# Gates one pair ahead and small work moved to ScalarE in a hybrid attention, recurrence and expert layer

## The diff under test

For B, six of the seven token-major projection blocks (before: five) come ahead of the turns of the heads, and VectorE rotates the heads earlier, in tile 0's routing. Still for B, the gates of output blocks 0 and 1 are computed between the last projection block and the turning of the softmax weights, and the gates of each next pair ahead of the branches of a pair; the order of the weights in the ring follows. For both fronts, these operations leave VectorE for ScalarE: the forget gates and `KH` (folded into the logarithm's scale and bias), the softmax sums (accumulated by the exponentials), the squares and their sums in the RMS norm, and the norm's weight (a scale of the copy of the turned `recT`). The row plan has new numbers.

```diff
-TOK_EARLY = 5
+TOK_EARLY = {"a": 5, "b": 6}
+MIX_ORDER = {"a": [...],
+             "b": [(0, False), (1, False), (2, False), (3, False), (0, True), (4, False), (5, False), (2, True),
+                   (6, False), (7, False), (4, True), (6, True)]}
-EARLY_ROWS, PAIR_ROWS, HALF_ROWS = 192, 10, 10
+EARLY_ROWS, PAIR_ROWS, HALF_ROWS = 176, 11, 11
-AT_CUM, AT_SOFT, AT_HGRN, AT_SOFT2, AT_CAUSAL, AT_STATE, AT_REC, AT_MIX, PAIR_STEP = 44, 50, 52, 56, 64, 68, 76, 90, 16
-ODD_STEP, AT_OUT, OUT_STEP, HGRN_STEP, STATE_STEP = 5, 148, 2, 3, 2
+AT_CUM, AT_SOFT, AT_HGRN, AT_SOFT2, AT_CAUSAL, AT_STATE, AT_REC, AT_MIX = 44, 52, 53, 54, 70, 71, 76, (90, 104, 118, 124)
+ODD_STEP, AT_OUT, OUT_STEP, HGRN_STEP, STATE_STEP = (5, 5, 5, 3), 131, 2, 1, 1
-FG_HEAD, ROPE_HEAD = 4, 6
+ROPE_HEAD = 4
-GELU_M = 5
+GELU_M = 7
@@ TensorE
+                def gates(m):
...
+                    if F is B:
+                        if m < 2:
+                            pe.wait_ge(F.score_out, F.nc)
+                        elif m >= 4:
+                            pe.wait_ge(F.gate_ready, 2 * (m - 1))
+                    b = gate_bank(F, m)
...
+                if F is B:
+                    gates(0)
+                    gates(1)
...
+                ahead = 0 if F is A else 2
                 for m in range(0, KC, 2):
-                    gates(m)
-                    gates(m + 1)
+                    for g in (m + ahead, m + ahead + 1):
+                        if g < KC:
+                            gates(g)
@@ ScalarE
+                act.wait_ge(bounds_ready, 1)
+                act.wait_ge(F.proj_out, HH)
                 for h in range(HH):
-                    act.wait_ge(F.fg_ready, h + 1)
-                    fn(F.HF[:, h, :], F.HF[:, h, :], ACT.Ln).then_inc(F.hgrn_ln, 1)
+                    fn(F.KH[:, h, :], F.HF[:, h, :], ACT.Identity, scale=nomlb[:, h:h + 1],
+                       bias=omlb[:, h:h + 1]).then_inc(F.fg_ready, 1)
+                act.wait_ge(F.fg_ready, HH)
+                for h in range(HH):
+                    fn(F.HF[:, h, :], F.HF[:, h, :], ACT.Ln, scale=omlb[:, h:h + 1],
+                       bias=lbv[:, h:h + 1]).then_inc(F.hgrn_ln, 1)
...
-                        last = fn(F.SC[:, c, j, :], F.SC[:, c, j, :], ACT.Exp, bias=F.mx[:, c, j:j + 1])
+                        last = fn(F.SC[:, c, j, :], F.SC[:, c, j, :], ACT.Exp, bias=F.mx[:, c, j:j + 1],
+                                  accum_out=F.den[:, c, j:j + 1])
...
+                if F is B:
+                    for c in range(F.nc // 2):
+                        scale_soft(c)
+                    for k in range(F.tok_early, N_TOK):
+                        copy_tok(k)
+                    sigmoids(0)
+                    for c in range(F.nc // 2, F.nc):
+                        scale_soft(c)
+                    sigmoids(1)
...
+                    for h in range(HH):
+                        fn(F.osq[:, h, :], bank[:, 2 + t % 2, h * DV:(h + 1) * DV], ACT.Square,
+                           accum_out=F.rms[:, t, h:h + 1]).then_inc(F.ms_ready, 1)
@@ VectorE
-                    steps(lambda: v.tensor_reduce(F.den[:, cs, :], F.SC[:, cs, :, :], AX_X, ALU.add))
...
-                gate = F.tok[:, :, G0:G0 + HH * DV].rearrange("p t (h e) -> p t h e", h=HH)
-                steps(lambda: v.tensor_tensor(gate, gate, normg[:, :].unsqueeze(1).unsqueeze(1).to_broadcast([P, nt, HH, DV]),
-                                              ALU.mult))
...
-                    steps(lambda: v.tensor_tensor(F.osq, F.otok[:, t, :, :], F.otok[:, t, :, :], ALU.mult))
-                    steps(lambda: v.tensor_reduce(F.rms[:, t, :], F.osq, AX_X, ALU.add))
...
-                if h == FG_HEAD:
-                    forget_gates(B)
```

More of the change, by code:

```diff
@@ L59, with mix_item @@
 AHEAD_BANK = (3, 6)
+def mix_item(m, branch):
+    return I_MIX + 3 * (m // 2) + (2 if branch else m % 2)
+MIX_ORDER = {"a": [(m, k) for p in range(0, KC, 2) for m, k in ((p, False), (p + 1, False), (p, True))],
+             "b": [(0, False), (1, False), (2, False), (3, False), (0, True), (4, False), (5, False), (2, True),
+                   (6, False), (7, False), (4, True), (6, True)]}
 SLOTS = 8
@@ L122, in at_mix @@
 def at_mix(m):
-    return AT_MIX + PAIR_STEP * (m // 2) + ODD_STEP * (m % 2)
-assert at_mix(GELU_M) <= NE < at_mix(GELU_M + 1)
+    return AT_MIX[m // 2] + ODD_STEP[m // 2] * (m % 2)
+assert at_mix(GELU_M) <= NE < AT_OUT and GELU_M == KC - 1
 PI2_A = 6.28125
@@ L141, in __init__ @@
         self.n, self.nc = nt * P, 2 * nt
+        self.tok_early = TOK_EARLY[name]
+        self.order = list(range(I_MIX)) + [mix_item(*z) for z in MIX_ORDER[name]] + list(range(I_OUT, ITEMS))
         self.xT_in = sem(f"{name}_xT_in")
@@ L274, in build @@
         omlb = sb("omlb", [P, HH])
+        nomlb = sb("nomlb", [P, HH])
+        eps = sb("eps", [P, 1])
         ang = small[:, 0:32].rearrange("p (t k) -> p t k", t=T)
@@ L305, in build @@
         setup_done = sem("setup_done")
+        bounds_ready = sem("bounds_ready")
         step = sem("step")
@@ L371, in build @@
         B.SQ, B.BC = view(176, 2, B.n), view(179, 2, B.n)
-        B.kendT, B.AT = view(140, B.nt, HH, DK), view(146, B.nt, HH, P)
+        B.kendT, B.AT = view(34, B.nt, HH, DK), view(40, B.nt, HH, P)
         B.ST = [state_in[:, :, :]] + [view(150 + 2 * k, HH, DV) for k in range(1, B.nc)]
@@ L377, in build @@
         B.mixT = view(140, KC, B.n)
-        B.sig = view(152, 2, 2, B.n)
+        B.sig = view(48, 4, 2, B.n)
         B.s12 = view(140, B.nt, 2 * PH * NK)
@@ L400, in item @@
         def item(F, k):
-            return kept[k] if k < KEPT else ring[:, (F.item0 + k - KEPT) % RING, :]
+            return kept[k] if k < KEPT else ring[:, (F.item0 + F.order.index(k) - KEPT) % RING, :]
         def item_in(eng, F, k):
@@ L408, in item_in, with gate_bank @@
             else:
-                n = F.item0 + k - KEPT
+                n = F.item0 + F.order.index(k) - KEPT
                 eng.wait_ge(w_in[n % RING], 16 * (n // RING + 1))
+        def gate_bank(F, m):
+            return 4 + 2 * m if F is B and m < 2 else 4 * (m % 2)
         def item_used(eng, F, k):
@@ L456, in load @@
                     return
-                n = F.item0 + k - KEPT
+                n = F.item0 + F.order.index(k) - KEPT
                 if n >= RING:
                     old = n - RING
-                    item_used(sp, *((A, old + KEPT) if old < RINGED else (B, old - RINGED + KEPT)))
+                    item_used(sp, *((A, A.order[old + KEPT]) if old < RINGED else (B, B.order[old - RINGED + KEPT])))
                 sp.dma_start(item(F, k), w_items[k]).then_inc(w_in[n % RING], 16)
@@ L476, in _ @@
                              (lbl[:, :, :], lb_logits), (freq[:, :], inv_freq.partition_broadcast(P)),
-                             (normg[:, :], norm_g.partition_broadcast(P))):
+                             (normg[:, 0:1], norm_g)):
                 sp.dma_start(dst, src).then_inc(consts_in, 16)
@@ L487, in _ @@
                 sp.dma_start(ln_gb[:, k, :], ln1[k, :].partition_broadcast(P)).then_inc(norm_in, 16)
-            for k in range(I_MIX, ITEMS):
+            for k in A.order[I_MIX:]:
                 load(A, k)
-            for k in range(KEPT, ITEMS):
-                load(B, k)
-                if k == I_MIX + RING:
+            for at, k in enumerate(B.order):
+                if at >= KEPT:
+                    load(B, k)
+                if at == I_MIX + 2 * RING:
                     sp.wait_ge(B.rec_turned, B.nt)
@@ L593, in project_tok @@
                         last.then_inc(F.proj_done, 1)
-                for k in range(TOK_EARLY):
+                for k in range(F.tok_early):
                     project_tok(k)
@@ L630, in front @@
                     last.then_inc(F.score_done, 1)
-                for k in range(TOK_EARLY, N_TOK):
+                for k in range(F.tok_early, N_TOK):
                     project_tok(k)
+                def gates(m):
+                    k = mix_item(m, False)
+                    item_in(pe, F, k)
+                    w = item(F, k).rearrange("p (c n) -> p c n", n=P)
+                    if F is A and m >= 2:
+                        pe.wait_ge(F.mix_out, m - 1)
+                    if F is B:
[4 more added lines that the diff above has]
+                    b = gate_bank(F, m)
+                    for g in range(2):
+                        for c in range(KC):
+                            last = mm(bank[:, b + g, 0:n], w[:, g * KC + c, :], F.act_in[:, c, :],
+                                      start=c == 0, stop=c == KC - 1)
+                    last.then_inc(F.gate_done, 1)
+                if F is B:
+                    gates(0)
+                    gates(1)
                 if F is A:
                     pe.wait_ge(B.xT_in, 16)
-                    pe.wait_ge(F.proj_out, 2 * N_HQF + TOK_EARLY)
+                    pe.wait_ge(F.proj_out, 2 * N_HQF + F.tok_early)
                     project_hqf(B, 0, AHEAD_BANK[0])
```

(78 more changed lines are left out.)

3 lines of the change are left out of this document (removed).

## What the kernel has to compute

```python
# x: (1, 512, 1024) float32; CHUNK 64, 8 query heads and 2 KV heads of 64, 4 recurrent heads of 128
proj = x @ w_in                                  # q, k, v | hq, hf, hi, hg | ga, gh
attn = sliding_window_gqa_sinks(aq, ak, av, sinks, positions)
#   partial rotary; s = q k * scale over this chunk and the one before
#   m = max(max(s), sink); p = exp(s - m); w = p / (sum(p) + exp(sink - m)); o = w v
rec = hgrn2(hq, hf, hi, hg, lb, norm_g)
#   fg = lb + (1 - lb) * sigmoid(hf); kh = 1 - fg; bcum = cumsum(log(fg)) in a chunk
#   o = intra-chunk + state part; o * rsqrt(mean(o^2) + 1e-6) * norm_g * silu(hg)
mixed = sigmoid(ga) * (attn @ w_proj_attn) + sigmoid(gh) * (rec @ w_proj_hgrn)
x = layer_norm(ALPHA * x + mixed @ w_out)
# PEER: 8 heads, 128 x 128 product keys, 16 experts per head and token
x = layer_norm(ALPHA * x + sum_k g_k * gelu(u[e_k] . x) * v[e_k])
```

## Where the time went without the edit

| | us |
|---|---|
| median of three runs | 1506.83 |
| span of the profiled execution | 1504.4 |
| TensorE busy | 1420.3 (94%) |
| VectorE busy | 1106.3 (74%) |
| ScalarE busy | 370.2 (25%) |
| GpSimd busy | 664.9 (44%) |

### Profiler output for the unedited kernel

How to read it: one execution, slowest core, us unless ns; L and a number is a source line. 1 busy time by engine, 2 the same in 40 slices (tenths; PEclk the granted TensorE clock), 3 DMA queues, 4 the chain that set the end, 5 groups by cost and what they waited for, 6 DMA issues and landing times.

```text
span 1504.4 us, 20650 instructions
## 1 busy us (share of the span) xinstructions
PE 1420.3 (94%) x7586; PEld 1276.9 (85%) x7586; DVE 1106.3 (74%) x2380; ACT 370.2 (25%) x1052; POOL 664.9 (44%) x580
## 2 busy tenths in 40 slices
PE   7899998979999989999999999999999999999990
PEld 7798876855556856699999999999999999999990
DVE  1412799988677888999999799999744455555678
ACT  2611211741001011211211787878300000000000
POOL 0000355555556465453333476766533334434452
PEclk9999999797999999999999999999999999999995
DMA  8486888766999979799999999999999999999994
GB/s 338 167 278 224 311 271 320 263 231 250 412 389 368 378 306 374 282 376 337 319 312 319 331 403 409 406 409 407 380 409 396 390 409 409 409 409 409 409 386 180
DMA packets 136342, 518.44 MB, mean 345 GB/s; under 512 B 15793, under 2 KB 18609, under 8 KB 127793
## 3 DMA queue, kind: packets, MB, share of 16 engines
q0 software_dynamic: 82944, 302.03, 53.3%
q1 hardware_dynamic: 53296, 215.09, 37.3%
HBM read 513.88 MB, written 3.15 MB: 344 GB/s over the span
## 4 chain that ended last, share of the span: by engine, by line
PE 60%; DMA 22%; DVE 7%; issue 5%; ACT 3%; POOL 3%; SPq 0%; DVEq 0%
PE bank L861 24%; DMA arena<-v_d,arena 13%; PE bank L841 8%; PE bank L749 7%; PE bank L591 4%; DMA arena<-u_d,x_eidx 4%; DMA arena<-v_d,x_eidx 4%; PE bank L880 3%; PE bank L565 3%; POOL arena L1761 3%; DVE arena L1274 2%; PE bank L761 2%; PE bank L763 2%; PE bank L782 2%; DVE arena L1263 1%
## 5 line engine op out<-in xcount | busy, mean ns | idle before, releaser
L1761 POOL DMA_INDIRECT arena<-u_d,arena x256 | 321.8, 1257 | 411.6 <-DVE arena L1263 176.9
L1761 POOL DMA_INDIRECT arena<-v_d,arena x256 | 282.2, 1102 | 319.1 <-DVE arena L1274 247.2
L1274 DVE SCALAR_TENSOR_TENSOR arena<-arena 128x1024 f32<-128x1024 f32 x254 | 316.5, 1280 | 129.2 <-DMA arena<-v_d,arena 125.7
L861 PE MATMUL bank<-arena 128*128 128x224 f32 x2048 | 398.8, 354 | 3.2 <-DMA arena<-u_cols_d 3.2
L886 PEld LDWEIGHTS bank<-arena 128*128 128x128 f32 x2112 | 390.1, 190 | 2.9 <-issue 2.2
L886 PE MATMUL bank<-arena 128*128 128x224 f32 (+2 forms) x2112 | 391.1, 348 | 1.4 <-DMA arena<-v_cols_d 1.4
L861 PEld LDWEIGHTS bank<-arena 128*128 128x128 f32 x2048 | 384.3, 191 | 3.7 <-issue 3.4
L1263 DVE CUSTOM_DVE_ANT_0 arena<-arena 128x1024 f32<-128x1024 f32 x288 | 341.2, 1218 | 60.8 <-DMA arena<-u_d,x_eidx 35.0
L841 PE MATMUL bank<-arena 128*128 128x128 f32 (+1 forms) x512 | 116.1, 386 | 1.4 <-ACT arena L1085 1.4
L749 PE MATMUL bank<-arena 128*128 128x128 f32 (+1 forms) x512 | 113.7, 383 | 0.0
L841 PEld LDWEIGHTS bank<-arena 128*128 128x128 f32 x512 | 78.5, 193 | 35.3 <-issue 2.1
(11 more groups left out here) (232 smaller groups left out, 1218.7 us busy)
## 6 DMA issues: line engine op xcount, KB each, us to landing
arena<-w_items_d SPq DMA_DIRECT2D x66, 1024.0 KB, 6.3
arena<-u_cols_d SPq DMA_DIRECT2D x128, 512.0 KB, 6.6
arena<-v_cols_d SPq DMA_DIRECT2D x128, 512.0 KB, 8.0
arena<-u_d,arena POOLq DMA_INDIRECT x256, 7.8
arena<-v_d,arena POOLq DMA_INDIRECT x256, 8.5
arena<-ln_d SPq DMA_DIRECT2D x4, 512.0 KB, 10.8
out_d<-arena SPq DMA_DIRECT2D x8, 256.0 KB, 3.0
arena<-xT_d SPq DMA_DIRECT2D x1, 1536.0 KB, 19.7
```

Source lines behind the costliest of these rows:

```text
L861: last = mm(bank[:, 4 + c % 2, 0:ND], u_buf[:, c % UBUFS, k, :], B.act_in[:, k, P:P + ND], start=k == 0, stop=k == KC - 1)
L1274: v.scalar_tensor_tensor(out=to, in0=rows[:, s, :], scalar=wv[:, k:k + 1], in1=to, op0=ALU.mult, op1=ALU.add).then_inc(row_used, 1)
L1761: pool.indirect_dma_start(rows[:, r % SLOTS, :], None, table, bass.IndirectOffsetOnAxis(index, 0)).then_inc(landed[r % SLOTS // 2], 16)
```

## Expected

TensorE was taken to set the pace in the front of tiles 1 to 3, VectorE's rows and DMA the end. 26 us gained less 10 for rows gives 16: 1506.8 to about 1490 us, 8 in 10 between 1475 and 1502.

## Timing with the edit

New time over old: 1.0103, so slower.

The changed kernel took 1521.71 us (median of four runs, 1519.01 to 1525.27) against 1506.2 us (median of four runs of the kernel before, 1500.67 to 1507.0); the ratio of the times is 1.0103, with a 95% interval of 1.0083 to 1.0123. The change made the kernel slower by 1%. The profiled execution has a span of 1517.2 us against 1504.4 us, so 12.8 us are there to be found in the trace.

A forecast was written before the change was run, and what follows sets the result against it.

The forecast's parts named there:

- The two pauses of TensorE go, 13 of 14 us: Front of tiles 1 to 3: the pause before the heads' turns gives 7 us, the softmax pause 6 of 6.75 us.
- The clock comes back for 10 us: Stretches from 250 us: with the pauses gone, the granted clock returns for about half of some 22 us lost, 10 us.
- Shorter waits for VectorE in the recurrence, 3 us: Recurrence in the front of tiles 1 to 3: TensorE waits less for VectorE, gaining 3 us.
- Together 26 us on TensorE: Front of tiles 1 to 3: filled pauses, returned clock and shorter recurrence waits sum to an estimated 26 us on TensorE.
- Eight rows fewer give back 10 us: End of the kernel: 8 fewer gathered rows at the one-hot phase's start, 1.28 us each at 409 GB/s, cost 10 us.
- The way to the other side: VectorE late to the one-hot phase, TensorE waiting some 12 us, ScalarE's work eating the pause: about 1512 us; slower 0.08.

## Looking back

### Why the prediction was wrong

The forecast was 1490 us (1475 to 1502), a gain; the kernel took 1521.7 us. The main cause of the loss: TensorE did not alone hold up the front of tiles 1 to 3. Once its pauses are filled, it waits there for the gathered rows on VectorE (13.5 and 14.2 us in one wait in the two kernels that have the new order and the old row plan). The new plan removes that wait by taking 17 rows out of the front, and these have to be done later, where VectorE and then the DMA queues are full. The changed kernel has 264 instead of 272 rows done when its one-hot phase begins at 834.7 us (before: 834.4), and it needs 682.5 us from there instead of 670.0. These 12.5 us are nearly all of the 12.8 us by which its profiled span is longer; the three stretches ahead of it cancel (4.5 longer, 10.4 shorter, 6.2 longer). In all seven profiles the last stretch is 670 to 673 us with 272 rows done and 682 us with 264.

Set against the forecast, 16 us less: the first dense block was to come 26 us earlier and came 6.0 us earlier, the dense stretch up to the one-hot phase was to stay as it was and grew by 6.2 us, and the end was to lose 10 us and lost 12.5. That is 20, 6 and 2.5 us, together the distance of 29 us from -16 to +12.8.

**The two pauses of TensorE go, 13 of 14 us.** Right as far as it went: the one before the turns of the heads disappeared, and of the one in the softmax 1.98 us were left. As a gain it failed. With the new order alone, row plan and small work as before, TensorE filled 10.3 us of the pauses and then waited 13.49 us for VectorE ahead of the output projection, which began 0.6 us earlier than before; the kernel took 1512.1 us, 0.39% more. A part of that wait, not measured by itself, goes back to where the fixed row counts put the rows: VectorE had stood idle for 8.7 us at the masked scores, which the gates had pushed back on TensorE. In the changed kernel the output projection begins at 473.5 instead of 481.5 us without such a wait, with fewer rows done. That the new code with the old plan still has the wait (14.2 us) and with the new plan has none shows that the plan removes it; whether the same number of rows in other places would do it too was not tested.

**The clock comes back for 10 us.** The forecast took back about half of 22.5 us that were lost between 250 and 350 us. In these 100 us 7.5 came back (22.5 to 15.0), but the next 50 us lost 9.0 instead of 3.0, so that from 250 to 400 us the granted clock cost 25.5 us before and 24 us after (100% less the clock, times the stretch). So as a gain it was 1.5 us and not 10. In the changed kernel TensorE had been busy without a pause up to the turns of the heads and idle for 1.07 us after them, and still the score matmuls that followed went from 0.38 us for a pair at 273 us to 0.63 us at 276 us. In all these kernels the low stretches hold the chain of small matmuls (turns, scores, products with the values, states), which the change leaves as it was; whether that chain is what lowers the clock was not tested by itself. The Trainium skill, in "TensorE: Matmul & The Clock Gate", Part 1, says that the clock is set by how busy the array has been recently. The trace agrees in the dense blocks, where TensorE is busy for 150 of 150 us from 650 to 800 us at a granted clock of 1.00; between 350 and 400 us it shows as busy for 46.9 of 50 us, and the clock is 0.82.

**Shorter waits for VectorE in the recurrence, 3 us.** TensorE's waits there did shrink (5.0 to 2.6 us), but a new one of 2.8 us stands ahead of the masked scores, where the new plan puts six more rows.

**Together 26 us on TensorE.** This is the term that failed: it priced the front as if TensorE alone set its pace. The first dense block began 6.0 us earlier (625.60 against 631.57). The front of tiles 1 to 3 was 10.4 us shorter, and in the new code with the row plan of before it was 5.9 us longer (466.5 against 460.6) instead of 26 us shorter. The front of tile 0, of which the prediction said nothing, took 4.5 us more. It is one tile's chain of dependent steps, in which ScalarE is on the path: there the logarithms with scale and bias took 1.65 us instead of 0.91, the four new forget-gate operations 1.64 us, and eight exponentials with their sums 3.2 us instead of 2.43. The gates of tile 0 start at 74.4 us with the moves alone and at 71.4 us before. With the moves to ScalarE alone the kernel took 1507.8 us, ratio 1.0001 (0.9990 to 1.0012): 3.1 us lost up to the projections of tiles 1 to 3, 3.4 won back in the front behind them, nothing in all.

**Eight rows fewer give back 10 us.** This is the cost at the end, and it was right in kind and nearly in size, 12.5 us. The prediction counted only these 8 and took the rest of the 17 rows taken from the front as free to move. They weren't: VectorE had 1.9 us to spare at the gate weights before (done at 831.2, TensorE there at 833.1 us), and with nine more rows between the front and the one-hot phase TensorE waited 4.5 us for it, and that stretch grew by 6.2 us. With 8 rows put back there this wait was 17.25 us, and the kernel took 1519.8 us (1.0051 to 1.0098 times before), not clearly less than the changed kernel.

**The way to the other side.** For "slower", given 8%, the forecast had VectorE late to the one-hot phase, TensorE waiting there for 12 us, and ScalarE's work eating the pause, for 1512 us. The first part is what happened, at 4.5 us; the second did not, as the softmax pause kept only 1.98 us. What made the result worse than that was the front's gain itself, 6 us instead of 26.

The new code with the row plan of before took 1516.2 us (ratio 1.0053), the row plan alone with the old code 1539.4 us (1.0208), both together 1521.7 us (1.0103). So undoing one half does not give the forecast gain: the code loses by itself with the old plan, since TensorE then waits for the row work, and the plan that lets TensorE run ahead pays for it in rows. By the medians, the new order alone (1.0039), the moves alone (1.0001) and both (1.0053, 1.0034 to 1.0071) add up within their intervals; in the profiles the two together reach the one-hot phase 12.0 us late where they are 4.0 us late and 0.3 us early apart, but the profile of both is of the slowest of nine runs. Of the 7.2 us between it and the order alone at the start of the projections of tiles 1 to 3 (176.2 against 168.9 us), 7.1 are there when tile 0's gates start (76.56 against 69.43 us). Tile 0's longer chain, 3 us by the moves alone, is in them; the rest is open. A better plan for the new code, above all one with as many rows in the front and more of them ahead of the masked scores, was not looked for, so it stays open whether the new code could gain.

### What to carry to other kernels

Where an engine off the critical path also carries a long queue of filler work, its slack has to be measured before the critical engine is sped up: a filled pause can come back as a wait where the two next meet (10.3 us filled, 13.49 us waited). Fixed counts of filler work also go stale when the order around them changes: with the order changed and the counts kept, VectorE stood idle for 8.7 us in one place and came late to the next. When a plan moves fillers out of one stage, follow them to the stage where they are done and price them there; compare the count of fillers done at a common point late in the kernel, for here the time from that point to the end went with that count in all seven profiles. And a move of small operations to a mostly idle engine can cost time where that engine is on a chain of dependent steps, as in tile 0's front here: look there first.

### What the runs showed of the hardware

An exponential with an accumulated sum on ScalarE is two instructions in the record. The rows of line L1073 of the changed kernel, with minimum, median and maximum in ns, against that on L1030 of before:

```profile
L1073 ACT ACTIVATE arena<-arena,small x24: 384/385/386, 296.6 to 305.4; 128x128 f32<-128x128 f32 x24
L1073 ACT ACTIVATION_READ_ACCUMULATOR arena<-arena,small x24: 185/185/187, 296.9 to 305.7; 128x1 f32 x24
```
```profile
L1030 ACT ACTIVATE arena<-arena,small x24: 384/386/387, 286.8 to 293.5; 128x128 f32<-128x128 f32 x24
```

The exponential itself is as long as without the sum, and from the first start to the last 23 of them took 8.8 us instead of 6.7: 0.09 us more for each. The gates in the softmax pause also bring a table load for their sigmoids (L1092) behind the scaling of the weights (L1084) and the copies (L1012): two loads where before there was one (at 311.20 us). The timeline of ScalarE after:

```profile
309.23 3.61 ACT L1084 ACTIVATE arena<-arena,small 128x128 f32<-128x128 f32 x12
312.86 1.28 ACT L1012 ACT_TABLE_LOAD   x1
314.16 0.94 ACT L1012 ACTIVATE arena<-bank 128x256 f32<-128x256 f32 x3
315.11 1.28 ACT L1092 ACT_TABLE_LOAD   x1
316.40 0.87 ACT L1092 ACTIVATE arena<-bank 128x384 f32<-128x384 f32 x2
```

The Trainium skill, in "ScalarE: Activation LUTs", section "What ACT_TABLE_LOAD costs", gives about 1283 ns for the load, and the trace agrees with 1.28 us; the page adds a drain of about 1380 ns, of which these lines show nothing, as the instructions on both sides stand within 0.02 us of the load.
